# Attention's steps run forward and backward in turns

## What was changed

Even steps keep the order logits, transposes, values. Odd steps run backward: values, transposes, logits. ScalarE and VectorE copy the transposes of an odd step ahead of that step's exponentials and reductions; in even steps behind them, as in all steps before. Values come five steps behind the logits instead of four.

```diff
-TURN_LAG, WEIGH_LAG = 3, 4
+TURN_LAG, WEIGH_LAG = 3, 5
...
 # ScalarE; exps(j) and copy_turned(x) hold the two loops that stood here
+        for j in range(NU + TURN_LAG):
+            if j % 2:
+                copy_turned(j - TURN_LAG)
+                exps(j)
+            else:
+                exps(j)
+                copy_turned(j - TURN_LAG)
...
 # VectorE, step(j)
+            if j % 2:
+                copy_turned(j - TURN_LAG)
             for i in here(j):
                 ...
                 if i:
                     finish_sums(i - 1)
             if j == NU:
                 finish_sums(NU - 1)
-            for x in here(j - TURN_LAG):
-                ...
+            if j % 2 == 0:
+                copy_turned(j - TURN_LAG)
...
 # TensorE
+            if j % 2 == 0:
+                logits_of(j)
+                for x in here(j - TURN_LAG):
+                    turn(x)
+                for x in here(j - WEIGH_LAG):
+                    weigh(x)
+            else:
+                for x in here(j - WEIGH_LAG):
+                    weigh(x)
+                for x in here(j - TURN_LAG):
+                    turn(x)
+                logits_of(j)
```

More of the change, by code:

```diff
@@ L778, in scalar, with exps @@
             convert_at.setdefault(at, []).append(p)
-        for j in range(NU + TURN_LAG):
+        def exps(j):
             for i in here(j):
@@ L790, in scalar, with copy_turned @@
                                  accum_out=tot[:, i, hh:hh + 1]).then_inc(s["exps"], 1)
-            for x in here(j - TURN_LAG):
+        def copy_turned(j):
+            for x in here(j):
                 for g in groups_of[x]:
@@ L837, in finish_sums, with copy_turned @@
                     scale_probabilities(v, i, hh).then_inc(s["scaled_by_v"], 1)
+        def copy_turned(j):
+            for x in here(j):
+                for g in groups_of[x]:
+                    if copied_by_v[g]:
+                        v.wait_ge(s["turned"], g + 1)
+                        if x >= PT_RING:
+                            v.wait_ge(s["pv_mm"], x - PT_RING + 1)
+                        src, dst = group_shape(g)
+                        v.tensor_copy(dst, src).then_inc(s["pt_by_v"], 1)
         def step(j):
@@ L1027, in weigh, with logits_of @@
             mm.then_inc(s["pv_mm"], 1)
-        def step(j):
+        def logits_of(j):
             for i in here(j):
@@ L1041, in step @@
                     logits(i, hh)
[L1042 to L1045, removed]
+        def step(j):
+            if j % 2 == 0:
[10 more added lines that the diff above has]
+                logits_of(j)
         def compress(b):
```

## The computation

```python
# heads 0-3: compressed keys, all keys, and a 512 window, three branches gated and added
o = g[..., 0:1] * o_cmp + g[..., 1:2] * o_slc + g[..., 2:3] * o_win
# heads 4-7: causal attention with a rope part in the logits (64 + 32 rows)
o_b = causal_block_attention(q_full, k_full, v, (MLA_NOPE + MLA_ROPE) ** -0.5)
# heads 8-15: a window of 128 with sinks
o_c = banded_attention(q_c, k_c, v_c, SWA_WINDOW, rel_bias[NSA_HEADS:], sinks)
mixed = jnp.concatenate([o_a, o_b, o_c], axis=-1) * jax.nn.silu(z)
return x + rms_norm(mixed @ w_out, g_post)
```

## Where the time went without the edit

| what | value |
| --- | --- |
| time, median of 3 (lowest to highest) | 2552.54 us (2551.54 to 2557.43) |
| profiled execution: its time / its span | 2549.81 us / 2548.0 us |
| TensorE busy over the span | 2439.0 us (96%) |
| VectorE / ScalarE / GpSimd busy over the span | 1290.9 / 659.0 / 654.2 us |
| attention of layer 0 in the trace | about 165 to 265 us |
| attention of layer 1 in the trace | about 464 to 564 us |
| 212 to 230 us (pairs with rope): TensorE / VectorE / ScalarE / GpSimd busy | 17.93 / 13.02 / 12.08 / 11.52 us |

### Profiler output for the unedited kernel

One profiled execution on the slowest core, in us unless ns is written; L12 is line 12 of the kernel. 1 busy time (PEld: TensorE's weight loads), 2 busy tenths in 40 slices (PEclk: granted clock), 3 DMA queues, 4 the chain that ended last, 5 costly groups with the idle time before them and its releaser, 6 DMA issues. The chain is left out here.

```text
span 2548.0 us, 34880 instructions
## 1 busy us (share of the span) xinstructions
PE 2439.0 (96%) x13142; PEld 1958.1 (77%) x13142; DVE 1290.9 (51%) x1918; ACT 659.0 (26%) x1331; POOL 654.2 (26%) x510
## 2 busy tenths in 40 slices
PE   8999999995999999999999998999999998999997
PEld 6776777664888887887888886888887886888885
DVE  5557465555433345777433334333345877433344
ACT  3037321461311102533311102211102533311101
POOL 2016410371333212003333312233212003333211
PEclk9999999998999999999999999999999999999998
DMA  6220232101222321312222321232321312232322
GB/s 251 67 96 18 66 123 69 38 3 62 94 99 99 112 91 62 108 52 75 91 94 95 115 101 62 91 96 93 112 100 59 108 45 82 84 99 97 119 91 78
DMA packets 58090, 222.71 MB, mean 87 GB/s; under 512 B 6341, under 2 KB 8533, under 8 KB 57725
## 3 DMA queue, kind: packets, MB, share of 16 engines
q1 hardware_dynamic: 53712, 206.87, 24.5%
q10 hardware_dynamic: 4268, 14.33, 1.5%
HBM read 219.05 MB, written 5.80 MB: 88 GB/s over the span
## 5 line engine op out<-in xcount | busy, mean ns | idle before, releaser
L177 DVE CAST two_hi<-two_raw 128x1024 fp32r<-128x1024 f32 (+1 forms) x292 | 220.0, 754 | 902.7 <-PE bank L246 890.1
L239 PE MATMUL bank<-xh,two_hi 128*128 128x512 f32 x1728 | 429.8, 391 | 0.2 <-ACT up_sg L1600 0.2
L246 PE MATMUL bank<-xl,two_hi 128*128 128x512 f32 x1728 | 427.5, 389 | 0.0
L242 PE MATMUL bank<-xh,two_lo 128*128 128x512 f32 x1728 | 426.8, 389 | 0.0
L179 DVE TENSOR_TENSOR two_lo<-two_raw,two_hi 128x1024 fp32r<-128x1024 f32 (+1 forms) x292 | 401.0, 1373 | 10.0
L242 PEld LDWEIGHTS bank<-xh,two_lo 128*128 128x128 f32 x1728 | 324.4, 188 | 67.5
L246 PEld LDWEIGHTS bank<-xl,two_hi 128*128 128x128 f32 x1728 | 324.4, 188 | 67.2
L239 PEld LDWEIGHTS bank<-xh,two_hi 128*128 128x128 f32 x1728 | 323.0, 188 | 68.6 <-issue 1.3
L1621 POOL TENSOR_TENSOR up_hm<-up_sg,up_hm 128x512 f32<-128x512 f32 x88 | 197.4, 2244 | 557.1 <-ACT up_hm L1603 557.1
L239 PE MATMUL bank<-hh,two_hi 128*128 128x512 f32 x704 | 171.7, 392 | 0.0
L246 PE MATMUL bank<-hl,two_hi 128*128 128x512 f32 x704 | 171.4, 390 | 0.0
(11 more groups left out here) (288 smaller groups left out, 2921.5 us busy)
## 6 DMA issues: line engine op xcount, KB each, us to landing
two_raw<-in_up SPq DMA_DIRECT2D x180, 512.0 KB, 3.3
two_raw<-in_down SPq DMA_DIRECT2D x64, 704.0 KB, 4.0
one_raw<-in_w_in SPq DMA_DIRECT2D x44, 512.0 KB, 3.4
two_raw<-in_w_in SPq DMA_DIRECT2D x40, 512.0 KB, 3.3
one_raw<-in_w_out SPq DMA_DIRECT2D x16, 512.0 KB, 3.3
two_raw<-in_w_out SPq DMA_DIRECT2D x16, 512.0 KB, 3.5
w<-in_w ACTq DMA_DIRECT2D x2, 2048.0 KB, 18.6
x<-in_x SPq DMA_DIRECT2D x4, 512.0 KB, 6.5
```

Of the source, the lines that this page charges most:

```text
L177: v.tensor_copy(st.hi[:, h, 0:w], st.raw[:, r, 0:w]).then_inc(st.hi_made, 1)
L239: pe.matmul(out[:], st.hi[:, slot, k * P:(k + 1) * P], xh[:, h * kp + k, :], start=h == 0 and k == 0, stop=False)
L242: pe.matmul(out[:], st.lo[:, slot, k * P:(k + 1) * P], xh[:, h * kp + k, :], start=False, stop=False)
L246: mm = pe.matmul(out[:], st.hi[:, slot, k * P:(k + 1) * P], xl[:, h * kp + k, :], start=False, stop=h == pieces - 1 and k == kp - 1)
```

## On the chip

New time over old: 1.0058, so slower.

The changed kernel takes 2566.48 us (median of 5 runs, 2564.82 to 2569.79), beside 2552.06 us for the kernel before (median of 5, 2548.09 to 2557.43): 1.0058 times as long, 95% interval 1.0044 to 1.0072. It is 14.4 us slower.

The account below looks back on a forecast made before the run. TensorE was taken to set attention's pace. Joined borders give 8.3 us a layer, less 1.5, 4 and 0.5, leaving 2.3 us a layer, 4.6 us in all: 2547.5 us, range 2537 to 2557.

Parts of the forecast that it names:

- No product is added, and a joined border saves 0.21 us for logits, 0.16 us for values; 22 and 23 borders make 8.3 us a layer: In attention, joining logits at 22 borders and values at some 23 gives at most 8.3 us a layer.
- GpSimd is busy 28.79 of 32.00 us in the sliding window, so half of the 3 us gained there is lost: Sliding-window part: GpSimd, scaling probabilities, is about as busy as TensorE (29.09 us), so 1.5 us a layer goes.
- Copies of transposes behind the exponentials of an even step, eight waits of 0.5 us, 4 us a layer: Even steps: ScalarE's copies stand behind late exponentials; transposes wait for them eight times a layer, costing 4 us.
- Logits 3 behind the first transposes: 0.5 us: In attention, logits 3 now stand behind the first transposes and their scaling, costing 0.5 us a layer.
- The forecast's way to the other side: Attention's waits for copies become about 1 us at ten places a layer, 10 us; near 2560 us; slower, 0.20.

## Looking back

### Why the prediction was wrong

The forecast was 2547.5 us, 4.6 us faster; measured were 2566.48 us, 14.4 us slower. The main cause is a loop: in odd steps the logits stand behind the transposes, so that whatever holds the transposes up also holds up the logits, and with them VectorE's reductions; behind these, in VectorE's list, stand reciprocals that GpSimd needs for the scaling of the next transposes. TensorE's waits in one layer's attention went from 7.2 to 19.4 us, all of them now before transposes: 14.4 us for GpSimd's scaling, which had been 1.1 us. Attention became 10.4 us longer in the two layers; the rest of the 14.4 us lies behind it and is not shown to come from the change. With values joined at the same borders, but logits never behind transposes and the other engines in the old order, the kernel took 2546.40 us, 0.9970 times before, faster also than with the values five steps behind and nothing else (2550.80 us, 0.9999); with TensorE's new order kept and only VectorE's and ScalarE's lists reordered (reciprocals of even pairs early, copies always first) it took 2554.26 us, 1.0002 times before.

- "No product is added, and a joined border saves 0.21 us for logits, 0.16 us for values; 22 and 23 borders make 8.3 us a layer": the price was right between neighbours of one shape, the sum was too large. Eight passes of 256-key logits held TensorE 1.06 us, against two times 0.64 before. But 7 of the 23 value borders have a pair of compressed keys on one side, and there nothing is saved: 0.81 and 0.36 us, as apart. In the changed kernel the borders gave about 6.0 us a layer; joining the values alone gave 2.2 us of the 3.7 forecast. The Trainium skill, page "TensorEngine Tiling (Array Packing)", section "Key Properties", says that a change of tiling mode drains TensorE; logits (64 rows), transposes (128x128) and values (64 columns) are three shapes, and the trace agrees as far as a border between them costs 0.14 to 0.22 us. That these shapes are such modes, and the cost such a drain, no run here shows.

- "GpSimd is busy 28.79 of 32.00 us in the sliding window, so half of the 3 us gained there is lost": this step failed, and it is the one that decided. A busy share was read as a limit of throughput, and the order of its inputs was not followed. It put 1.5 us a layer on GpSimd; in the whole of attention the waits for GpSimd grew by 13.3 us a layer, from 1.1 to 14.4. The sliding window lost 2.6 us a layer instead of gaining 1.5, with 8.9 us of these waits, while GpSimd itself was less busy (78% of the stretch, from 89%). The reciprocal of an even pair stands in VectorE's list behind the reductions of the next pair, and these now wait for logits that TensorE does last in the odd step: a loop of 4.27 us for two steps in the trace after, against 3.39 before. Moving the reciprocals ahead cut the waits for GpSimd there to 3.5 us with the same work on GpSimd. Reciprocals that are about as late in the old order of steps cost little: 1.0013 times before.

- "Copies of transposes behind the exponentials of an even step, eight waits of 0.5 us, 4 us a layer": the mechanism was right, the size too large. All waits for copies sum to 5.0 us in five waits, against 3.1 us in seven before: 1.9 us more, in fewer and longer waits, up to 1.7 us. One of them, of 1.59 us, was followed by 4 us at a granted clock of 0.57, which hold 4 x 0.57 = 2.3 us of work at full clock. But in the other layer the same wait was followed by a clock of 1.00, and the kernel before lost as much to the lower clock elsewhere in attention, so this adds nothing to the loss. With ScalarE and VectorE always copying first these waits fell to 1.3 us and the first part to the length of before.

- "Logits 3 behind the first transposes: 0.5 us": right. Before, TensorE waited 0.53 us before these logits and 0.52 us before the transposes; after, 1.46 us before the transposes, 0.4 us more.

- The forecast's way to the other side was the copies alone, 10 us a layer, 2560 us. It ended on that side, and beyond, but the larger part came by the reciprocals.

What the joined borders gave is what the sum leaves over. In layer 0 waits grew by 12.2 us, the lower clock took 1.7 us before and after, and attention was 6.2 us longer: 6.0 us were given. In layer 1 waits grew by 11.9 us, the clock took 1.7 us less than before, and attention was 4.2 us longer: 6.0 us again, not 8.3. In the sliding window some is given back at the end: from the last logits to the output projection 8.95 us passed before, 5.97 us after; 1.7 us of this is the lower clock there before (a mean of 0.80 over the last 8.58 us). The 4.5 us or so that the two traces differ behind attention are mostly the clock too: 22.0 us of TensorE's work at the lower level before, 30.7 us after. Why it stays low for longer there is open.

The two reasons, late reciprocals and late copies, don't add. The changed kernel with the reciprocals moved early took 1.0043 times as long as before, with copies always first 1.0041, with both 1.0002: where one wait was removed, the next one down the same list of TensorE held the transposes, or the low clock came at another place. The traces show both: waits in the two layers sum to 38.3 us in the changed kernel, 28.5 us with the reciprocals early, 31.5 us with copies first, 25.6 us with both, while the lower clock took at most 3.4, 9.1, 8.5 and 5.1 us of attention. One part of the change was never undone by itself: the copies of odd steps ahead of their exponentials.

### What to carry to other kernels

Before turning the order of steps on one engine, follow a product's inputs through the lists of the other engines, in the new order: an instruction that used to be early for free (a reciprocal behind the next reduction) may become the last link of a loop. Keep independent work ahead of work that may wait: putting logits behind the transposes took away what had filled their waits, while joining the values, which nothing else waits on soon, kept a gain. Count as joined only borders whose two sides have the same shape. A busy share near 90% of an engine is not yet a limit; ask whether it is ever idle for want of an input.

### What the runs showed of the hardware

TensorE's granted clock fell behind some waits inside attention, and not behind others of the same length. In layer 0 of the changed kernel TensorE was busy 2.31 of 4.00 us, with one wait of 1.59 us, and the next 4 us had a mean clock of 0.57, between the two levels of 1.2 and 2.4 GHz and near the lower; the eight transposes there took 1.85 us instead of 1.09. In layer 1 the same wait, of 1.59 us, was followed by a clock of 1.00. The kernel before has such falls too: at the end of its attention, with waits of 1.06 and 1.27 us, the mean clock was 0.80 over 8.58 us, and in its layer 1 one came with waits of 0.65 and 0.37 us only (0.57 from 492 to 496 us). So these runs show that the clock can fall where TensorE waits, not which waits do it. The Trainium skill, page "TensorE: Matmul & The Clock Gate", section "What's actually happening", says that the throttled clock is the default and activity releases it; the trace agrees as far as it shows a fall to about the lower level beside such waits.

TensorE did not pull logits ahead of transposes that waited: until 173.92 us it was idle for 1.59 us, with logits behind the transposes in its list, which in the kernel before ran in that wait. The same page of the Trainium skill, section "The mechanism", says that products keep their order strictly; the trace agrees.
